# The first loads and the first two GLU units of a convolutional decoder layer, put in another order

### What does this kernel compute?

```python
def layer(x, hist_a, hist_b, g_mix, w_in, conv_a_w, conv_b_w, conv_b_bias, ln_b_g, ln_b_b,
          w_out, g_ffn, w_gate, w_up, w_down):
    h = rmsnorm(x, g_mix)                       # D_MODEL 1024
    z = jnp.einsum('btd,dc->btc', h, w_in)      # 1024 -> 5 * 512
    b_gate, c_gate, v, glu_val, glu_gate = jnp.split(z, 5, axis=-1)
    conv_a, new_a = causal_dwconv(c_gate * v, hist_a, conv_a_w)      # width 3
    y_a = b_gate * conv_a
    u_b = glu_val * jax.nn.sigmoid(glu_gate)
    conv_b, new_b = causal_dwconv(u_b, hist_b, conv_b_w)             # width 31
    y_b = jax.nn.silu(layernorm(conv_b + conv_b_bias.astype(conv_b.dtype), ln_b_g, ln_b_b))
    x = x + jnp.einsum('btc,cd->btd', jnp.concatenate([y_a, y_b], axis=-1), w_out)
    h2 = rmsnorm(x, g_ffn)
    f = jax.nn.silu(jnp.einsum('btd,df->btf', h2, w_gate)) * jnp.einsum('btd,df->btf', h2, w_up)
    x = x + jnp.einsum('btf,fd->btd', f, w_down)                     # D_FF 2816
    return x, new_a, new_b
# a final rmsnorm follows; all in float32
```

### What does the change do?

The x of block 0 comes in two halves on two queues, the first on SyncE's and the second on ScalarE's; the parameters are issued behind them. Slab 1 is issued only when the first half of block 1's x has landed, slab 2 when the second half has. The order of units becomes (0,0), (0,1), (1,0), (1,1), so that slab 0 serves two units ahead of slab 1's first. The first two units take each row of h for value and gate in turn, into two banks. VectorE squares rows 5, 6 and 7 of block 1, and block 1's sum is taken whole between the first two units.

```diff
-FIRST_ON_VECTOR = (2, 5, 7)
+ON_VECTOR = {(0, 2), (0, 5), (0, 7), (1, 5), (1, 6), (1, 7)}
...
     if g == 0:
-        return [(0, 0), (1, 0), (0, 1), (1, 1), (2, 0), (2, 1), (3, 0), (3, 1)] + [(j, 2) for j in range(4)]
+        return [(0, 0), (0, 1), (1, 0), (1, 1), (2, 0), (2, 1), (3, 0), (3, 1)] + [(j, 2) for j in range(4)]
...
-            return 2 * bi + (dc // 4 if (g, bi) != (0, 0) else 0)
+            return 2 * bi + dc // 4
...
+            def glu_by_rows(j, bi):
+
+                n0, n1 = GROUPS[0][3][bi]
+                n = slab_glu(0, j)
+                w.wait_ge(*after("slab_in", n))
+                banks = [bank(("val", 0, j, bi), ("val_free", 0, j, bi)), bank(("gate", 0, j, bi), ("sig", 0, j, bi))]
+                for kc in range(8):
+                    w.wait_ge(*after("h", 0, "n1", bi, kc))
+                    for m, k in enumerate(banks):
+                        mm = e.matmul(ps[:, k, 0:n1 - n0], wsl[:, n % NSLOT, (2 * kc + m) * 128:(2 * kc + m + 1) * 128],
+                                      row(hT, 0, bi, kc), start=(kc == 0), stop=(kc == 7))
+                mm.then_inc(sem["mm_glu"], hit("mm_glu", ("val", 0, j, bi), ("gate", 0, j, bi)))
...
-                    glu(g, j, bi)
+                    if g == 0 and i < 2:
+                        glu_by_rows(j, bi)
+                    else:
+                        glu(g, j, bi)
...
-                    if g == 0 and i < 2:
-                        stat(0, "n1", 1, 4 * i, 4 * i + 3)
+                    if g == 0 and i == 0:
+                        stat(0, "n1", 1)
...
+            n = GROUPS[0][3][0][1]
+            e.dma_start(out=row(xin, 0, 0, 4, 4), in_=x_d[:, BLOCK_AT[0, 0] + 4 * n:BLOCK_AT[0, 0] + 8 * n]).then_inc(
+                sem["x_in0_1"], hit("x_in0_1", ("x_in", 0, 1), by=16))
             table("natural_log_exp_and_others")
...
+            for bi in range(2):
+                for dc in range(8):
+                    if (bi, dc) in ON_VECTOR:
+                        s = square_slot((0, "n1", dc, bi), ("stat", 0, "n1", dc, bi))
+                        slot_before[dc, bi] = before_slot.get(s)
+                    else:
+                        square(0, "n1", dc, bi)
+                        s = sq_of[0, "n1", dc, bi]
+                    before_slot[s] = ("stat", 0, "n1", dc, bi)
+                root(0, "n1", bi, bcr)
...
-            for dc in FIRST_ON_VECTOR:
-                first_square(dc)
+            first_squares(0)
             for dc in range(8):
                 apply_h(0, "n1", 0, dc)
+            first_squares(1)
             for dc in range(8):
                 apply_h(0, "n1", 1, dc)
...
             for n in range(NSLOT):
+                if 0 < n < 3:
+                    w.wait_ge(*after("x_in", 0, 1 + n))
                 load_slab(n)
...
+                    if (g, bi) == (0, 0):
+                        e.dma_start(out=par[:, :], in_=par_d[:, :]).then_inc(sem["par_in"], hit("par_in", ("par_in",), by=16))
...
-            e.dma_start(out=par[:, :], in_=par_d[:, :]).then_inc(sem["par_in"], hit("par_in", ("par_in",), by=16))
             load_x(0)
```

### Where does the old version spend its time?

How to read it: one execution, slowest core, us unless ns; L and a number is a source line. 1 busy time by engine, 2 the same in 40 slices (tenths; PEclk the granted TensorE clock), 3 DMA queues, 4 the chain that set the end, 5 groups by cost and what they waited for, 6 DMA issues and landing times.

```text
span 828.6 us, 14763 instructions; the slowest of 8 cores (826.0 to 828.6 us)
## 1 busy us (share of the span) xinstructions
PE 798.3 (96%) x4768; PEld 789.4 (95%) x4768; DVE 535.4 (65%) x968; ACT 294.6 (36%) x602; POOL 136.7 (17%) x192
## 2 busy tenths in 40 slices
PE   3899999999999999999999999999999999999995
PEld 3799999999999999999999999999999999999994
DVE  2357778688763477752776968788676246777336
ACT  2532336632330033345642326642333003343332
POOL 1022001611001100005400100460000010000342
PEclk9899999999999999999999999999999999999997
DMA  8549554744434544349639874552442444342605
GB/s 254 174 133 310 136 162 152 246 149 153 153 105 140 188 153 153 138 151 322 204 91 336 256 186 152 204 183 72 154 137 75 136 161 144 137 153 90 190 20 210
DMA packets 33434, 138.06 MB, mean 167 GB/s; under 512 B 3904, under 2 KB 14592, under 8 KB 24000
## 3 DMA queue, kind: packets, MB, share of 16 engines
q0 software_dynamic: 17344, 100.21, 36.6%
q1 hardware_dynamic: 15728, 36.12, 14.5%
q10 hardware_dynamic: 288, 0.79, 0.2%
HBM read 118.88 MB, written 10.03 MB: 156 GB/s over the span
## 4 chain that ended last, share of the span: by engine, by line
PE 91%; DVE 3%; DMA 2%; issue 2%; ACT 0%; DVEq 0%; POOL 0%; ACTq 0%; POOLq 0%
PE ps L388 44%; PE ps L409 23%; PE ps L414 11%; PE ps L460 6%; PE ps L476 6%; DMA wsl<-w 2%; PE ps L373 1%; DVE tmp L926 1%; DVE X L811 1%; DVE X L943 1%; PE ps L489 0%; PE ps L485 0%; DVE yfT L881 0%; DVE yfT L936 0%; DVE tmp L930 0%
## 5 line engine op out<-in xcount | busy, mean ns | idle before, releaser
L388 PE MATMUL ps<-hT,wsl 128*128 128x384 f32 (+1 forms) x1152 | 200.2, 332 | 7.7 <-DMA wsl<-w 4.4
L388 PEld LDWEIGHTS ps<-hT,wsl 128*128 128x128 f32 x1152 | 194.2, 192 | 11.4 <-issue 11.1
L388 PE MATMUL ps<-yfT,wsl 128*128 128x384 f32 (+1 forms) x1176 | 193.5, 324 | 0.9 <-DMA wsl<-w 0.9
L388 PEld LDWEIGHTS ps<-yfT,wsl 128*128 128x128 f32 x1176 | 191.2, 188 | 1.1 <-issue 1.1
L1211 POOL DMA_DIRECT2D wsl<-w x70 | 37.9, 543 | 464.6 <-PE ps L388 313.0
L1005 DVE TENSOR_TENSOR X<-X,ps 128x384 f32<-128x384 f32 (+1 forms) x96 | 50.4, 530 | 98.7 <-PE ps L388 72.0
L414 PE MATMUL ps<-hT,wsl 128*128 128x256 f32 (+1 forms) x608 | 107.5, 308 | 0.0
L414 PEld LDWEIGHTS ps<-hT,wsl 128*128 128x128 f32 x608 | 97.2, 188 | 0.0
L671 ACT ACTIVATE tmp<-ps 128x384 f32<-128x384 f32 x66 | 32.4, 491 | 113.3 <-PE ps L409 108.9
L1171 DVE TENSOR_TENSOR wsum<-wsl 128x512 fp32r<-128x512 f32 x76 | 52.2, 686 | 31.6 <-PE ps L409 31.6
L589 ACT ACTIVATE sq<-X 128x384 fp32r<-128x384 f32 (+1 forms) x96 | 47.1, 505 | 68.5 <-DVE X L1005 41.1
(11 more groups left out here) (93 smaller groups left out, 977.2 us busy)
## 6 DMA issues: line engine op xcount, KB each, us to landing
wsl<-w POOLq DMA_DIRECT2D x70, 1024.0 KB, 5.5
wsl<-wd POOLq DMA_DIRECT2D x28, 704.0 KB, 4.3
xin<-xT SPq DMA_DIRECT2D x10, 768.0 KB, 18.9
X<-xT SPq DMA_DIRECT2D x10, 768.0 KB, 9.1
yT<-X SPq DMA_DIRECT2D x10, 384.0 KB, 2.4
yT<-X SPq DMA_DIRECT2D x4, 768.0 KB, 12.1
hT<-wd POOLq DMA_DIRECT2D x4, 704.0 KB, 10.7
cbuf<-yfT SPq DMA_DIRECT2D x16, 144.0 KB, 13.6
```

Of the source, the lines that this page charges most:

```text
L388: mm = e.matmul(ps[:, k, 0:n1 - n0], weights[:, (kc * mw + m) * 128:(kc * mw + m + 1) * 128], src(bi, kc), start=(kc == 0), stop=(kc == kc ...
```

### How long did it take before?

| | |
|---|---|
| time, median of 3 | 830.23 us (830.09 to 830.65) |
| the profiled execution's own time | 830.14 us |
| its span, slowest core | 828.6 us |
| PE busy | 798.3 us, 96% |
| DVE, ACT, POOL busy | 535.4, 294.6, 136.7 us |
| PE share of the chain that ended last | 91% |
| DMA share of that chain | 2% |
| PE's waits in the first 70 us | squares of ScalarE 9.3, slab 4.4, h 2.2 us |

### What was expected?

The prediction took the loads and first two norms ahead of block 1's h to hold TensorE, so the end moves by the start's gain: 830.2 less 4.7 is 825.5 us, range 823.5 to 827.8.

### Faster or slower?

The kernel needs nearly the same time, 0.39% less.

The kernel after takes 827.12 us (median of 10 executions) against 830.43 us for the kernel before on the same chip: ratio 0.9961, 95% interval 0.9951 to 0.9972, a gain of 3.3 us.

What follows compares the result with a forecast made beforehand.

Steps and rivals of the forecast that it cites:

- All work behind the start keeps its order, so the end moves by what the start gains: Whole kernel: TensorE runs without a gap once block 1's h flows, so the start's gain of 4 to 6 us stays.
- Before, the second half of block 1's x, its squares, sum and root bring h: Start of the kernel before: that half ends ScalarE's wait at 21.05 us; h flows from 25.36 to 29.68.
- Slab 0 and the first half of block 1's x land at 13.8 us once slab 1 is out of their way: Early loads: with slab 1 kept out, both land at 13.8 us; before, slab 0 landed at 15.5 us.
- The second half of block 1's x near 16.5 us, 4.5 us earlier: Early loads: another 0.79 MB at 352 GB/s takes 2.2 us, so this half comes near 16.5 us with some sharing.
- VectorE's share of the squares takes another 1 us off: Block 1's squares: VectorE takes three of them, which takes about another 1 us off.
- Block 1's sum near 18.7 us, h from 20.0: Behind unit (0, 0), ending near 17.6 us: sum ends near 18.7, h flows from about 20.0 to 24.4 us.
- By rows, unit (0, 1) ends 0.6 to 1.4 us behind h: First unit on block 1's h: ends 0.6 to 1.4 us behind h, near 25.4 us.
- Slab 1, issued near 13.8, lands at about 22 and is wanted at 25.4, so no wait: Held load before unit (1, 0): at half the bandwidth it needs until about 22 us, wanted at 25.4, no wait expected.
- A low clock laid wholly on a busy engine costs about 1 us more: TensorE at 1.2 GHz, 28.5 to 34.5 us before, partly while waiting for h: wholly on busy work, about 1 us more.
- Units (0, 0), (1, 0) and (0, 1) done 4 to 6 us earlier, less what the clock takes: First three units: done at 27.3 to 29.2 us against 33.1, a gain of 4 to 6 us before the clock's cost.

### Why the kernel became faster, and by less than the mechanism promised

**The main cause.** Behind the first unit, TensorE cannot go far before h of block 1 is there. Before, h stood behind two things that ended almost together: the second half of block 1's x, landing at 21.0 us, and unit (1, 0), behind which half of block 1's sum stood. The change takes both away: slab 1 is issued only at about 16 us, so by 21 us the slab queue has moved 1.10 MB instead of 2.47 (cores 7 and 4) and that half lands at 17.7 us; and unit (1, 0) comes later. h of block 1 then starts at 22.1 us rather than 25.0 (medians of the eight cores, one profiled execution each). That by itself mostly moves 2.1 to 2.3 us of work, unit (1, 0), from ahead of h to behind it. It becomes a gain because unit (0, 1), the first behind h, runs two products for each row of h while the next row is being written. On the slowest cores the units (1, 0), (0, 1), (1, 1) and (2, 0) took 14.8 us of TensorE before and 11.4 after, while its waits in the first 70 us stayed at 15.9 and 15.8. Without the held slabs and all else changed, x lands at 21.1 and h starts at 24.7 us, and the kernel keeps only 0.9 of the 3.3 us (ratio to the kernel before 0.9989 instead of 0.9961). With value and gate one after the other and all else changed, 35.3 us pass from the first row of h to the last GLU product rather than 33.1, and it keeps only about 1 of the 3.3 us (ratio 0.9987).

**The order of units.** The held slab must not be wanted early: with the slabs held in the old order of units, unit (1, 0) waited for slab 1 until 25.8 us on the core read, and the kernel took 7.6 us more than before (ratio 1.0092). The held slabs, the new order with the whole sum of block 1 between the first two units, and those two units by rows, alone put into the kernel before, give ratio 0.9958: they are the whole gain. No kernel was run in the old order with both x early and slab 1 in time. That unit (1, 0) would then still hold the sum until about 23 us is read from the trace of the kernel before, where it ended at 23.20 us.

Point by point, what was forecast:

- *All work behind the start keeps its order, so the end moves by what the start gains.* Right: the last GLU product came 3.6 us earlier (medians), the end 3.3 us.
- *Before, the second half of block 1's x, its squares, sum and root bring h.* Half of it. On seven of the eight cores unit (1, 0) ended 0.2 to 0.4 us after those squares and released the sum; that this unit stood in front of h was left out.
- *Slab 0 and the first half of block 1's x land at 13.8 us once slab 1 is out of their way.* This step failed. On the slowest core both came as before: the first unit, opened by slab 0, started at 15.75 us (before 15.79) and the squares of that half at 15.78 (before 15.81). The 0.6 us between the medians of the first unit, 14.7 and 15.3, is within scatter. Slab 1 had not been slab 0's rival: put into the kernel before, the held slabs alone gave a first unit at 15.0 and the three parts 15.3 us. The x beside it was the rival: of the 1.91 MB moved in the first 10 us on the slowest core, slab 0 had 0.52. With both halves of block 0's x on one queue slab 0 had 0.78 to 1.03 MB by then, and the first unit started at 12.65 us (median).
- *The second half of block 1's x near 16.5 us, 4.5 us earlier.* Right in kind, too large: 17.7 us, 3.3 earlier.
- *VectorE's share of the squares takes another 1 us off.* Failed. With all squares of block 1 back on ScalarE the ratio stayed at 0.9963. The squares overlap the first unit and the sums.
- *Block 1's sum near 18.7 us, h from 20.0.* Failed by 2 us in the medians and by 3 on the slowest core. There slab 0 was 1.95 us late, and the eight sums stand on TensorE behind the first unit and took 2.1 us, not the 1.1 us forecast: 15.75 + 3.76 + 2.09 is 21.60 us, just before ScalarE takes the root. That chain, slab 0, unit (0, 0), eight sums, is also why the x and squares could no longer set the start of h.
- *By rows, unit (0, 1) ends 0.6 to 1.4 us behind h.* Right: it ended at 28.57, and h at 27.37 us.
- *Slab 1, issued near 13.8, lands at about 22 and is wanted at 25.4, so no wait.* No wait came, but by luck. On the slowest core it was issued at 16.24 and landed at 27.6 us, 11.4 us later instead of 8.2, and unit (1, 0) began at 28.41 only because h was late too. Wanted at 25.4 us, as forecast, a slab landing at 27.6 would have been over 2 us late. With block 0's x on one queue and h 1.1 us earlier, one core did wait for it, 0.3 us.
- *A low clock laid wholly on a busy engine costs about 1 us more.* The sign was wrong, and so was its place: before, it lay from 28.0 to 34.9 us on the slowest core, not from 28.5 to 34.5. The stretch at 1.2 GHz shrank from 6.8 us on six of eight cores (3.4 on two) to 3.4 us on six and none on two, and lay on the products that h paces. Unit (1, 1), which lay partly in it before, took 3.67 us from the gate before it to its own on the slowest core and takes 2.65 now: about 1 us gained. (On four of the eight cores it took 3.6 to 3.7 us before, on the other four 2.8 to 2.9.) The gain does not hang on it: with block 0's x on one queue, five cores had 6.8 us of it and the kernel was as fast (ratio 0.9950), though with h 1.1 us earlier.
- *Units (0, 0), (1, 0) and (0, 1) done 4 to 6 us earlier, less what the clock takes.* 4.7 us were forecast, 3.3 came. On the slowest cores the three units were done 2.4 us earlier (30.7 against 33.15 us), and the clock, forecast as a cost of about 1 us, then added 1 us. That 827.1 us lies in the forecast range of 823.5 to 827.8 is thus in part luck: two errors of opposite sign, and a slab that came in time only because h was late.

How much of the rows' 2.2 us is due to the shorter half clock stays open to some tenths of a us: among cores with 6.8 us at half clock the same stretch took 33.4 and 33.7 us by rows (medians in two kernels) and 35.4 without them, so an estimate gives the rows 1.7 to 2.0 us.

### What carries over to other kernels?

Loads issued early but wanted late take their share from what the first work waits for: hold them back by a wait on the load that matters, but only together with an order of work that doesn't want them sooner, as the hold alone cost 7.6 us, and with the new order and the units by rows 3.3 us were gained. Look at when the held load lands, not only at whether anything waits: here 1 MB took 11.4 us and came 0.8 us before it was wanted. Where an operand arrives row by row, run every product that uses a row before the next comes. When a wait is taken away, sum the work that stands in front of the same result on the engine itself (here one unit and eight sums, 6 us) before counting the whole of the wait as gained.

### What the hardware did that I had not expected

- **The form of one load went with the pace of another.** With block 0's x as halves on one queue, the first unit started at 12.65 us. As one transfer on one queue it started at 15.0 to 15.3 (medians of three kernels), and as halves on two queues at 14.7 to 15.9 (four kernels), which is no difference. The DMA view of the first 10 us of one core each, by queue: packets, MB, share of 16 engines. q0 carries slab 0. First one transfer on one queue (the three parts put into the kernel before), then the kernel after, then halves on one queue:

```profile
q1 hardware_dynamic: 331, 1.34, 59.6%
q0 software_dynamic: 49, 0.40, 13.2%
```

```profile
q1 hardware_dynamic: 339, 0.87, 38.8%
q10 hardware_dynamic: 144, 0.52, 21.1%
q0 software_dynamic: 64, 0.52, 15.2%
```

```profile
q1 hardware_dynamic: 371, 1.07, 48.5%
q0 software_dynamic: 104, 0.84, 27.7%
```

The total by then is alike, 1.74, 1.91 and 1.91 MB; what shifts is who gets it. Over eight cores each, slab 0 had 0.37 to 0.62 MB, 0.49 to 0.76 and 0.78 to 1.03 MB: only the third stands apart. It is not the number of queues, since both the first and the third use one for x. Slab 0's packets are 8 KB (0.84 MB in 104). A row of block 0's x is 8 KB per partition in one transfer and 4 KB in halves. The Trainium skill, "DMA: Bandwidth & Descriptors", section "Queues, rings and completion order", says that each DMA engine takes turns between the queues that have work, packet by packet. If a packet there is one of the profile's, then 8 KB against 8 KB gives slab 0 half, 4 KB on each of two queues gives it half, and 4 KB on one queue two thirds, which is an estimate. Two alike and the third higher is what the runs show; that packet size is the reason is not shown, as no run tested it by itself.

- **A small transfer behind large ones landed no sooner than they did.** The 30 KB of parameters landed 1.8 us after issue when they were first, 7.7 us behind half of block 0's x, and 10.9 us behind both halves, where VectorE waited for them before h of block 0. The DMA view of that kernel's first 60 us, KB each and median us to landing:

```profile
xin<-xT SPq DMA_DIRECT2D x2, 512.0 KB, 6.6
...
par<-params SPq DMA_DIRECT2D x1, 30.0 KB, 10.9
```

- **The recorded clock said 1.00 where the products ran at half pace.** The first unit's 16 products of 256 columns took 3.76 us in both kernels with PEclk 1.00, and the same number of products in unit (1, 0) of the kernel before took 2.14 to 2.32 us. The weight loads beside them show the same, 3.49 us for 16 against 2.10, so I go by the product times there and not by the clock's column. The Trainium skill, "TensorE: Matmul & The Clock Gate", Part 1, has 1.2 GHz as the state of an engine that has been idle; the products' pace agrees with that, and the recorded clock does not.
- **A long wait came with a long low stretch on most cores, not on all.** With the slabs held in the old order, TensorE stood for 5.6 us on core 0 up to 25.96. The half clock there lasted from 23.4 to 30.4 and from 33.6 to 40.6 us. Five of eight cores showed 13.7 us of it in all, beside 6.8 us in the kernel before, and the other three none, 6.8 and 17.1 us. The kernel lost 7.6 us where its h came 7.1 us later, so only about 0.5 us of the loss arose behind the start of h, in the clock or elsewhere.
